# Attention with 512 moving columns: values as the stationary operand, row sums by a matmul with ones, whole banks inverted on VectorE

### What does this kernel compute?

```python
att = jnp.einsum("bthc,btkc->bthk", q_lat, c_sel).astype(jnp.float32) * B_HEAD_DIM ** -0.5
att = jnp.where(valid[:, :, None, :], att, -jnp.inf)
p = jax.nn.softmax(att, axis=-1).astype(c_sel.dtype)
o_lat = jnp.einsum("bthk,btkc->bthc", p, c_sel)
return jnp.einsum("bthc,chd->bthd", o_lat, w_uv)
```

### Which lines change?

A group now has one head, up to four query blocks and always 512 columns. For two chunks of four query blocks each, a key tile of 128 keys is the stationary operand and the queries that see it move: usually one score matmul of 512 columns, in the diagonal part two with 512 columns in total. The order of the mask tiles in MT changes with it. The product with the values has the value tile Vh as the stationary operand and the masked weights as the moving one, so the output arrives transposed, and the transposes and their evictions on ScalarE are gone. The column of ones is gone as well: a third matmul over the same 512 columns, with a 128x128 matrix of ones, leaves the row sums in every partition of a bank of their own. There are again 72 groups in a pair of heads, in four units (10, 26, 10 and 26 groups). At the end of a unit VectorE copies the 128x512 output bank, inverts the whole 128x512 bank of sums, and multiplies the two. The weights have four buffers in place of three.

```diff
-    groups = [(hh, i, sg) for hh in range(2) for i in range(8) for sg in range(i + 1)]
+    def chunk_groups(c):
+        return ([[(kt, 0, 4)] for kt in range(16 * c + 4)]
+                + [[(16 * c + 4 + k, 1, 3), (16 * c + 12 + k, 3, 1)] for k in range(4)]
+                + [[(16 * c + 8 + 2 * m, 2, 2), (16 * c + 9 + 2 * m, 2, 2)] for m in range(2)])
+    CG = [chunk_groups(c) for c in range(2)]
+    groups = [(hh, c, m) for hh in range(2) for c in range(2) for m in range(len(CG[c]))]
+    UNIT = [0, 10, 36, 46, 72]
...
             def qk(n):
...
-                for k in range(4):
-                    kt = 4 * sg + k
-                    last = pe.matmul(ps[G % 3][:, k * 128:(k + 1) * 128], lhsT=KT[:, hh, kt * 128:(kt + 1) * 128], rhs=qT[hg % 2][:, hh, i * 128:(i + 1) * 128], start=True, stop=True)
+                for kt, j, nb in CG[c][m]:
+                    last = pe.matmul(ps[G % 3][:, o:o + nb * 128], lhsT=KT[:, hh, kt * 128:(kt + 1) * 128],
+                                     rhs=qT[hg % 2][:, hh, (4 * c + j) * 128:(4 * c + 4) * 128], start=True, stop=True)
...
+            def pv(n):
+                if m == 0 and U >= 2:
+                    pe.wait_ge(v_S, U - 1)
+                    if U >= 3:
+                        pe.wait_ge(v_O, U - 2)
+                pe.wait_ge(v_PT, G + 1)
+                for kt, j, nb in CG[c][m]:
+                    last = pe.matmul(ps[3 + 2 * U % 3][:, j * 128:512], lhsT=Vh[:, kt, hh, :], rhs=PTs[G % 4][:, o:o + nb * 128], ...)
+                last.then_inc(p_PV, 1)
+
+            def sums(n):
+                if m == 0 and U >= 1:
+                    pe.wait_ge(v_O, U)
+                for kt, j, nb in CG[c][m]:
+                    last = pe.matmul(ps[3 + (2 * U + 1) % 3][:, j * 128:512], lhsT=ones, rhs=PTs[G % 4][:, o:o + nb * 128], ...)
+                last.then_inc(p_SM, 1)
...
             for n in range(NG):
                 if n + 2 < NG:
                     qk(n + 2)
-                pe.wait_ge(v_PT, G + 1)
-                for k in range(4):
-                    last = pe.matmul(ps[3 + B % 3][:, 0:129], lhsT=PTs[G % 3][:, k * 128:(k + 1) * 128], rhs=Vaug[:, 4 * sg + k, hh, :], ...)
-                for b in out_slots(n):
-                    pe.transpose(out=psb[6 + u % 2][:, 0:128], in_=Ons[B % 2], identity=identb[:]).then_inc(p_To, 1)
+                pv(n)
+                if n:
+                    sums(n - 1)
+            sums(NG - 1)
...
+        def take_out(U):
+            dve.wait_ge(p_PV, NG * (U // 4) + UNIT[U % 4 + 1])
+            dve.tensor_copy(out=Ob[U % 2], in_=ps[3 + 2 * U % 3][:, :]).then_inc(v_O, 1)
+        def take_sums(U):
+            dve.wait_ge(p_SM, NG * (U // 4) + UNIT[U % 4 + 1])
+            dve.reciprocal(out=rb[U % 2], in_=ps[3 + (2 * U + 1) % 3][:, :]).then_inc(v_S, 1)
+        def normalise(U):
+            dve.wait_ge(v_S, U + 1)
+            dve.tensor_tensor(out=ybT[:, 2 * hg + hh, c * 512:(c + 1) * 512], in0=Ob[U % 2], in1=rb[U % 2], op=ALU.mult).then_inc(v_yb, 1)
...
                 dve.tensor_tensor(out=PTs[G % 4], in0=Es[G % 3], in1=MT[...], op=ALU.mult).then_inc(v_PT, 1)
-                    dve.reciprocal(out=rcp[:, 0:1], in_=ps[3 + B % 3][:, 128:129]).then_inc(v_ch, 1)
-                    dve.tensor_scalar(out=Ons[B % 2], in0=ps[3 + B % 3][:, 0:128], scalar1=rcp[:, 0:1], scalar2=None, op0=ALU.mult).then_inc(v_On, 1)
+                for v in range(3):
+                    if n == UNIT[v + 1]:
+                        take_out(4 * hg + v)
+                    if n == UNIT[v + 1] + 1:
+                        take_sums(4 * hg + v)
+                for v in range(3):
+                    if n == UNIT[v + 1] + 4:
+                        normalise(4 * hg + v)
+            take_out(4 * hg + 3)
+            take_sums(4 * hg + 3)
```

More of the change, by code:

```diff
@@ L122, in build_program @@
     pow2 = Vs(32)
-    rcp = Vs(4)
     wsT = Vs(1024, BF16)
@@ L164, in build_program @@
     qT = [V(112 * KB + s * 4 * KB, [2, 1024], BF16) for s in range(2)]
[L165 to L170, removed]
+    Vh = V(156 * KB, [32, 2, 128], BF16)
+    Es = [V((172 + s) * KB, [512], BF16) for s in range(3)]
+    PTs = [V((175 + s) * KB, [512], BF16) for s in range(4)]
+    wuk_s = [V((179 + 2 * s) * KB, [4, 256], BF16) for s in range(2)]
+    wuv_s = [V((183 + 2 * s) * KB, [4, 256], BF16) for s in range(2)]
+    Ob = [V((187 + 2 * s) * KB, [512], F32) for s in range(2)]
+    rb = [V((191 + 2 * s) * KB, [512], F32) for s in range(2)]
+    ones = V(195 * KB, [128], BF16)
     yaT = V(96 * KB, [16, 1024], BF16)
@@ L218, in build_program @@
     v_ones, p_pj, a_pj, v_pj = sem("v_ones"), sem("p_pj"), sem("a_pj"), sem("v_pj")
-    p_QK, a_E, v_PT, p_PV, v_On, p_To, a_yb = (sem("p_QK"), sem("a_E"), sem("v_PT"), sem("p_PV"), sem("v_On"),
-                                               sem("p_To"), sem("a_yb"))
+    p_QK, a_E, v_PT, p_PV, p_SM = sem("p_QK"), sem("a_E"), sem("v_PT"), sem("p_PV"), sem("p_SM")
+    v_O, v_S, v_yb = sem("v_O"), sem("v_S"), sem("v_yb")
     d_lng, d_lnb, d_bsb, d_ws, d_WA = sem("d_lng"), sem("d_lnb"), sem("d_bsb"), sem("d_ws"), sems("d_WA", 2)
@@ L246, in build_program, with mask_place @@
         mt_first.append(mt_first[-1] + len(mt_groups(i)))
-    groups = [(hh, i, sg) for hh in range(2) for i in range(8) for sg in range(i + 1)]
-    block_end = {n: 8 * hh + i for n, (hh, i, sg) in enumerate(groups) if sg == i}
-    NG = len(groups)
-    def out_slots(n):
-        return [b for m, b in sorted(block_end.items()) if m + 3 == n or (n == NG - 1 and m + 3 > n)]
+    def chunk_groups(c):
[3 more added lines that the diff above has]
+    CG = [chunk_groups(c) for c in range(2)]
+    CHUNK0 = [0, len(CG[0])]
+    groups = [(hh, c, m) for hh in range(2) for c in range(2) for m in range(len(CG[c]))]
+    NG = len(groups)
+    UNIT = [0, 10, 36, 46, 72]
+    def mask_place(i, sg):
+        c, j = i // 4, i % 4
+        s, first = sg - 4 * c, CHUNK0[c]
+        if s <= 0:
+            return 4 * (first + 4 * sg) + j, 4
+        if s == 2:
+            return 4 * (first + 16 * c + 8) + j - 2, 2
+        return 4 * (first + 16 * c + 4) + (j - 1 if s == 1 else 3), 4
     pj_free = []
-    na = nv = ny = 0
     for hg in range(8):
         for e in range(32):
[L261 to L267, removed]
-            for b in out_slots(n):
-                ny += 1
-                pj_free.append((a_yb, ny))
+            pj_free.append((a_pj if e % 2 == 0 else v_pj, 16 * hg + e // 2 + 1))
     NU, NI = 128, items_before(8)
@@ L316, in sp_program, with q_load @@
             sp.wait_ge(d_fe[s], 16 * NU // 4)
-        for hg in range(8):
-            if hg >= 2:
-                sp.wait_ge(p_QK, NG * (hg - 1))
+        def q_load(hg):
             sp.dma_start(out=qT[hg % 2], in_=q_d[2 * hg:2 * hg + 2].rearrange("a p n -> p a n")).then_inc(d_qT[hg % 2], 16)
-        sp.wait_ge(p_PV, 8 * NG)
-        sp.wait_ge(p_To, 128)
+        q_load(0)
+        q_load(1)
+        for U in range(32):
+            if U % 4 == 3 and U < 24:
+                sp.wait_ge(p_QK, NG * (U // 4 + 1))
+                q_load(U // 4 + 2)
+        sp.wait_ge(p_SM, 8 * NG)
+        sp.wait_ge(v_yb, 32)
         sp.dma_start(out=yaT, in_=u_d.rearrange("a p n -> p a n")).then_inc(d_ya, 16)
@@ L564, in qk @@
             def qk(n):
-                hh, i, sg = groups[n]
+                hh, c, m = groups[n]
                 G = hg * NG + n
@@ L568, in qk @@
                     pe.wait_ge(a_E, G - 2)
-                for k in range(4):
-                    kt = 4 * sg + k
-                    last = pe.matmul(ps[G % 3][:, k * 128:(k + 1) * 128], lhsT=KT[:, hh, kt * 128:(kt + 1) * 128], rhs=qT[hg % 2][:, hh, i * 128:(i + 1) * 128], start=True, stop=True)
-                last.then_inc(p_QK, 1)
+                o = 0
+                for kt, j, nb in CG[c][m]:
+                    last = pe.matmul(ps[G % 3][:, o:o + nb * 128], lhsT=KT[:, hh, kt * 128:(kt + 1) * 128],
+                                     rhs=qT[hg % 2][:, hh, (4 * c + j) * 128:(4 * c + 4) * 128], start=True, stop=True)
+                    o += nb * 128
+                last.then_inc(p_QK, 1)
+            def pv(n):
+                hh, c, m = groups[n]
+                G, U = hg * NG + n, 4 * hg + 2 * hh + c
+                if m == 0 and U >= 2:
[3 more added lines that the diff above has]
+                pe.wait_ge(v_PT, G + 1)
+                o = 0
+                for kt, j, nb in CG[c][m]:
+                    last = pe.matmul(ps[3 + 2 * U % 3][:, j * 128:512], lhsT=Vh[:, kt, hh, :], rhs=PTs[G % 4][:, o:o + nb * 128],
+                                     start=m == 0, stop=m == len(CG[c]) - 1 and o + nb * 128 == 512)
+                    o += nb * 128
+                last.then_inc(p_PV, 1)
+            def sums(n):
+                hh, c, m = groups[n]
+                G, U = hg * NG + n, 4 * hg + 2 * hh + c
+                if m == 0 and U >= 1:
+                    pe.wait_ge(v_O, U)
+                o = 0
```

(63 more changed lines are left out.)

### What did one profiled run look like?

How to read it: one execution, slowest core, us unless ns; L and a number is a source line. 1 busy time by engine, 2 the same in 40 slices (tenths; PEclk the granted TensorE clock), 3 DMA queues, 4 the chain that set the end, 5 groups by cost and what they waited for, 6 DMA issues and landing times.

```text
span 3469.5 us, 51953 instructions; the slowest of 8 cores (3444.3 to 3469.5 us)
## 1 busy us (share of the span) xinstructions
PE 2944.7 (85%) x17808; PEld 1520.6 (44%) x17808; DVE 1472.5 (42%) x2414; ACT 1190.0 (34%) x2086; POOL 153.1 (4%) x140
## 2 busy tenths in 40 slices
PE   3888899999998888888876526988699999999996
PEld 1444344444444555556552213433344444444442
DVE  2662687876776555555550451221301211201214
ACT  3651577777722665555652110000210000000002
POOL 1000000000000000000000000000000000000000
PEclk9999899999999999999998768998799999999998
DMA  7429223433473000000039307858635644654653
GB/s 191 148 96 150 40 53 64 71 66 73 95 164 86 14 14 14 14 14 17 2 52 180 49 10 130 153 117 136 111 49 85 85 62 73 85 73 61 85 73 121
DMA packets 269626, 275.29 MB, mean 79 GB/s; under 512 B 12992, under 2 KB 238272, under 8 KB 263232
## 3 DMA queue, kind: packets, MB, share of 16 engines
q0 software_dynamic: 225536, 156.08, 33.1%
q1 hardware_dynamic: 43840, 115.90, 10.3%
HBM read 390.28 MB, written 37.75 MB: 123 GB/s over the span
## 4 chain that ended last, share of the span: by engine, by line
PE 71%; DVE 12%; issue 7%; DMA 4%; ACT 4%; another core or an unknown queue 1%; DVEq 1%; ACTq 0%; SPq 0%; POOL 0%; POOLq 0%
PE ps L103 49%; PE ps L488 9%; PE ps L517 3%; PE ps L499 3%; DVE arena L939 3%; DVE arena L979 3%; PE ps L586 3%; ACT arena L802 2%; DMA arena<-w_in 2%; PE ps L571 1%; DMA arena<-w_ob 1%; PE ps L425 1%; DMA arena<-x_all 1%; DMA arena<-w_out 1%
## 5 line engine op out<-in xcount | busy, mean ns | idle before, releaser
L103 PE MATMUL ps<-arena 128*128 128x512 bf16 (+2 forms) x8832 | 1824.3, 367 | 128.4 <-DMA arena<-w_in 46.2
L103 PEld LDWEIGHTS ps<-arena 128*128 128x128 bf16 x8832 | 848.5, 98 | 1088.0 <-issue 220.3
L488 PE MATMUL ps<-arena 128*128 128x512 bf16 x2048 | 542.0, 382 | 0.0
L939 DVE TENSOR_SCALAR_CACHE_REDUCE arena<-arena 128x512 bf16<-128x512 f32 (+7 forms) x160 | 418.0, 2613 | 21.0 <-DVE arena L933 1.5
L764 ACT ACTIVATE arena<-ps,arena 128x512 bf16<-128x512 f32 x576 | 377.7, 689 | 97.5 <-PE ps L499 75.6
L802 ACT ACTIVATE arena<-ps 128x512 bf16<-128x512 f32 x576 | 314.4, 596 | 83.0 <-PE ps L571 67.8
L842 ACT ACTIVATE arena<-ps 128x512 f32<-128x512 f32 x88 | 52.5, 597 | 800.3 <-PE ps L103 800.2
L586 PE MATMUL ps<-arena 128*128 128x129 bf16 x2304 | 226.1, 221 | 105.9 <-DVE arena L979 102.5
L488 PEld LDWEIGHTS ps<-arena 128*128 128x128 bf16 x2048 | 201.7, 99 | 244.9 <-issue 7.8
L979 DVE TENSOR_TENSOR arena<-arena 128x512 bf16<-128x512 bf16 x576 | 240.7, 424 | 136.5 <-ACT arena L802 72.3
L1070 DVE TENSOR_TENSOR arena<-ps,arena 128x512 bf16<-128x512 f32 x88 | 60.9, 692 | 550.8 <-PE ps L103 550.8
(11 more groups left out here) (126 smaller groups left out, 1441.9 us busy)
## 6 DMA issues: line engine op xcount, KB each, us to landing
arena<-w_in POOLq DMA_DIRECT2D x27, 2048.0 KB, 18.9
arena<-x_all SPq DMA_DIRECT2D x32, 1024.0 KB, 5.8
arena<-w_ff_gate POOLq DMA_DIRECT2D x22, 1024.0 KB, 10.4
arena<-w_ff_up POOLq DMA_DIRECT2D x22, 1024.0 KB, 14.7
arena<-w_ff_down POOLq DMA_DIRECT2D x12, 1536.0 KB, 18.4
g_s<-arena SPq DMA_DIRECT2D x64, 256.0 KB, 2.6
arena<-g_s SPq DMA_DIRECT2D x64, 256.0 KB, 5.1
arena<-w_oa POOLq DMA_DIRECT2D x8, 1024.0 KB, 11.5
```

The source lines that it names most:

```text
L103: last = pe.matmul(out, lhsT=lhsT(kc), rhs=rhs(kc), start=kc == 0, stop=kc == n - 1)
L488: mm = pe.matmul(ps[3 + 4 * (u % 2)][:, :], lhsT=WF[u // 8 % 2][:, kc, c * 128:(c + 1) * 128], rhs=xnT[:, kc, th * 512:(th + 1) * 512], st ...
L939: dve.tensor_scalar(out=Mtm[:, 0:nk], in0=sc[:, 0:nk], scalar1=mid[:, c], scalar2=0.0, op0=ALU.is_gt, op1=ALU.add, accum_out=cnt[:, cc]).t ...
```

### What were the times without the change?

| | before |
|---|---|
| time, median of 3 runs (lowest to highest) | 3490.78 us (3471.94 to 3744.15) |
| span of the profiled execution, slowest core | 3469.5 us |
| busy: PE, DVE, ACT | 85%, 42%, 34% |
| score matmuls L571, 128 columns | x2304, 221.1 us busy |
| value matmuls L586, 129 columns | x2304, 226.1 us busy, 105.9 us idle before them |
| exponential L802, 128x512 | x576, 596 ns each |
| mask product L979, 128x512 | x576, 424 ns each |
| 128x512 f32 VectorE operation from PSUM, L1078 | 692 ns each |
| granted TensorE clock while the attention runs | 0.98 to 1.00 |

### Faster or slower?

The kernel now needs 3.2% more time.

| | before | after |
|---|---|---|
| time, median of 4 runs each (lowest to highest) | 3481.36 us (3469.09 to 3744.15) | 3594.32 us (3575.07 to 3599.96) |
| ratio to before, 95% interval | | 1.032 (1.028 to 1.036) |
| span of the profiled execution | 3469.5 us | 3574.0 us |
| attention, first score matmul to first matmul of the next stage | 1131.2 to 1819.1: 687.9 us | 1135.0 to 1935.2: 800.2 us |
| mean granted clock in the attention | 0.99 | 0.95 |

The change made the kernel 3.2% slower, and all of it lies in the attention. On the slowest core of each profiled execution (core 0 before, core 5 after) the attention grew by 112.3 us; over all eight cores it took 687.9 to 693.1 us before and 798.2 to 800.5 us after. The span grew by 104.5 us only, so the rest came out 7.8 us shorter; why is not shown, and the two spans are of different cores.

The account below looks back on a forecast made before the run. TensorE's instruction order, bound by the latency from scores to values, was taken to set the attention's pace. With group pace about unchanged, inversion stalls of 100 us, less some overlap, took about 3480 us to 3572, range 3515 to 3625.

Parts of the forecast that it names:

- The direction and the size: Whole kernel: slower, 3572 us from about 3480, range 3515 to 3625; chance of slower by over 2% 0.64.
- The pace of a group: Attention: 1.88 us from scores to values, scores two groups ahead; 0.37 us stall in three groups, 0.77 us a group.
- The forecast had the two cancel: Attention: savings on transposes, evictions and small inversions are spent on the third matmul; a pair stays about 57 us.
- The length of the inversion: VectorE, unit ends: inverting a 128x512 bank takes 3.3 to 3.7 us, at 7 ns an element.
- the sum of the stalls: TensorE at unit ends: some 3.5 us at each of three units, near 2 us at the fourth, 12.5 us a pair.
- its 100 us: Attention: unit-end stalls of 12.5 us a pair over eight pairs, less a little that overlaps.
- The way to the other side: Attention: latency stall vanishes, TensorE runs at 0.65 us a group, saving 80 us that pays for inversions; time stays 3490.

### Why was the prediction right, and which term of it was missing?

**The main cause.** The kernel became 3.2% slower (1.028 to 1.036) because a single 3.35 us instruction of VectorE, the inversion of a whole 128x512 bank, stands ahead of the mask products that TensorE waits for. The attention works through eight pairs of heads, each in four units, with one inversion a unit. At three units of every pair TensorE stood idle for some 2.74 us behind the inversion, and at the fourth for 1.60 us (3.88 us at the end of the last pair); after 19 of the 24 longer stalls its matmuls ran at half clock for a while. With the same inversion cut into eight pieces of 128x64, spread over the mask products, the kernel took 3483.01 us, 1.002 of before, with VectorE's busy time unchanged at 1560 us, and the attention 700.7 us in place of 800.2 us. With the inversion replaced by a 0.69 us copy it took 3485.01 us. The kernel before stood at 3474.04 us beside these runs, the changed kernel, at 1.032 of that, at 3585 us.

**The direction and the size** were right: 3572 us was forecast from 3480, with a range of 3515 to 3625, and 3594.32 us was measured.

**The pace of a group** was forecast from a latency and not from TensorE's columns: 1.88 us from scores to values, scores two groups ahead, three matmuls of 0.215 us, so 0.77 us a group. The trace after has three exponentials every 2.31 us, 0.77 us each. Without the third matmul, the row sums left out, the kernel took 3542.11 us, some 43 us less than 3585 us, where 576 matmuls of 0.215 us would be 124 us. That is the forecast mechanism: most of the added matmul lies in time in which TensorE waited anyhow. It also tells where the gain of the change went. Sixteen transposes, small inversions and evictions a pair are gone, but the saving was spent on the third matmul. The forecast had the two cancel. With the inversion in pieces or replaced by the copy the kernel stands at 1.002 to 1.004 of before, and the attention at 700.7 and 699.4 us, where it took 687.9 us on the slowest core and up to 693.1 us on the others: a small loss stays, of which no run shows the place.

**The length of the inversion** was worked out from inversions of one and eight elements, at 7 ns an element, as 3.3 to 3.7 us; it took 3.35 us, at 6.3 ns an element.

**The step that missed** is the sum of the stalls. The forecast put some 3.5 us at each of three units and near 2 us at the fourth, 12.5 us a pair; the clock had no term. By the traces a pair grew by 104.1 - 90.0 = 14.1 us, and the runs part it in three:

- The delay. TensorE's idle times are 3 x 2.74 + 1.60 = 9.8 us a pair. The forecast had each of the three some 0.8 us too long: from the start of an inversion to the next value matmul pass 3.77 us, and TensorE still had matmuls for the first 1.04 us of it.
- The half clock. With spare matmuls that fill the stall, which hold the clock up and leave the mask products as late, the kernel took 3554.47 us and a pair 100.6 us. So the half clock costs 104.1 - 100.6 = 3.5 us a pair, and what is left of the delay, against the 91.0 us of a pair with the inversion in pieces, is 9.6 us, in line with the idle times.
- The rest. A pair with the inversion in pieces took 91.0 us, 1.0 us more than before, where the forecast had no difference.

These make 9.8 + 3.5 + 1.0 = 14.3 us, against 14.1 measured. Stalls that were forecast too long by 2.7 us a pair were offset by 4.5 us that were not forecast. Over eight pairs that leaves 13 us of the 22 us between 3572 and 3594.32 us; another 8 us are what the forecast took off its 100 us for overlap, which did not show. That the sum came near is in part luck of this kind.

**The way to the other side** that was named, TensorE at 0.65 us a group with no stall by latency, did not come: TensorE still waited within every three groups, at 2.30 to 2.31 us for the three, in the stretches between the stalls.

### What carries over to other kernels?

In an in-order queue, what counts is how long a single instruction holds up those behind it, not only the engine's load. VectorE was 44% busy here, and 3.35 us in one piece cost 3% of the kernel; with the same work in 0.55 us pieces the kernel stood at 1.002 of before. So before a wide operation is put into the queue of an engine that feeds the bottleneck, compare its length with the work that is buffered ahead of the bottleneck (here 1.04 us), and cut it to fit. More buffers and a longer lead of the scores might serve as well; no run tried them.

Where TensorE waits on a loop through other engines, count what lies between issue and use: matmuls that fall into the wait are paid in part (a third here), and removing them brings back only that part.

### What did the runs show of the hardware that was not expected?

- The granted clock read 0.50 in the 2 us behind an idle time of 2.74 us between matmuls, with 512-column matmuls 0.43 us apart. The first such stretch shown held 8 matmuls; another in the same pair, from 1485.22 us on, held 14. Equal idle times did not act alike: 19 of 24 were followed by the half clock and five were not, and twice it came at the start of a pair, behind two waits of about 1.15 and 1.06 us.
- The price, 1.2 us a stall on average by the run with spare matmuls, is smaller than the 8 x 0.21 = 1.7 us of such a stretch. Part of the reason is that five of 24 stalls had none; that the rest falls into waits that were there anyhow is not shown.
- The kernel was faster for being given 288 useless matmuls: 3554.47 us, where the changed kernel stands at 3585 us.
- Short instructions of VectorE overlap at their edges: a 0.55 us inversion and a 0.36 us product fit into 0.75 us.
